# Pooling mixer: project first, pool by banded matmuls on TensorE; scale the gMLP mix on ScalarE

## The chip, the cores and the metric

The kernel runs on all 8 cores of one Trainium2 chip, and each core computes one prompt sequence and 16 of the 128 sample sequences; there is no traffic between the cores. The metric is the device time of the slowest core, in microseconds.

## The reference

It is one inference step of a four-layer trunk with a width of 1024, for 8 prompts of 2048 tokens and 128 single new tokens. Each layer has a mixer and a SwiGLU FFN (hidden width 2816), each fed by an RMS norm with shift and scale (adaLN) and added back through a gate. Layers 0 and 2 use a pooling mixer, layers 1 and 3 a chunked gMLP.

The pooling mixer cuts the 1024 channels into four groups of 256 with windows w = 2, 4, 8, 16:

```
pooled[t] = (sum of h[t-w+1 .. t]) / n - h[t]        # n = rows that exist, at most w
out       = ((pooled @ w_grp[g]) * scale) @ w_out    # w_grp: 256 x 256 for each group
```

For the sample tokens the earlier rows come from a history of 15 rows (`state_pool`). The last 15 rows of h are an output as well.

The gMLP mixer computes `u, v = h @ w_in`, normalises v over its channels (LayerNorm with g and b), mixes each chunk of 128 tokens by a lower triangular 128x128 matrix for each of 8 channel groups, adds a bias, multiplies by u and projects by `w_out`.

## The kernel before

Everything stays on chip. `xT` (f32), `hT` and `wk` (bf16) hold the activations with channels on the 128 partitions (8 tiles of channels) and tokens along the free dimension, in five blocks: four of 512 prompt tokens (blocks 0 to 3) and SB, the 16 sample tokens, which comes first in `ORDER` (L387). Weights come as 512 KB tiles into a ring of 8 slots (`wget_cols`, `wget_rows`), by DMAs on GpSimd's queue; input rows, history and outputs go by SyncE's queue. PSUM's eight banks are handed out in turn (`alloc_bank`).

Every instruction is recorded by a planner (`Plan.op`, L59): each engine executes its own in the order in which the code issues them, and each waits on semaphores for those that it depends on. Buffers are coarse: a `P.buf` is a whole tile. For a write the planner adds a wait for the last writer and for all readers, also where the last writer ran on the same engine (for TensorE alone these waits are left out, L78 to L84). Two ScalarE instructions that write one buffer so run one after the other's end.

`pipeline` (L377) runs stages over the blocks, shifted by one block per stage: in step s it issues stage 0 for block s, stage 1 for block s-1, and so on. After every step `step_pop` issues two tiles of the adaLN weights (TensorE: 16 matmuls of 17 columns each), as long as those of this layer are not done. For a pooling layer the stages are (L920): the stage before (loading and transposing x in layer 0, the last part of the FFN-down projection in layer 2), n1 (`norm_block`), `chain`, `grp`, `outp`, n2.

- `norm_block` (L517): ScalarE squares eight tiles into a ring of three, TensorE sums them with a matrix of ones, ScalarE makes the reciprocal root (Ln, Exp), VectorE multiplies eight tiles into `tmp`, ScalarE writes `hT` from them. For SB each column has three small VectorE operations and a cast.
- `chain` (L594): VectorE forms the sliding sums of each channel tile by doubling, in two halves of the arena (`R0a`, `R0b`, together also the staging area R0 for input rows), and writes sum/w - h to `wk`. For SB it loads the history into R1 twice (SyncE), TensorE sums it by a selection matrix, and `tok_major_out` turns the sample's h and sends it out through R1.
- `grp` (L639): for each 128 channels two matmuls of 512 columns with `w_grp`, and ScalarE writes the result times `pool_scale` back over `hT`.
- `outp` (`make_outproj`, L556): 64 matmuls of 512 columns per block from `hT`, and VectorE's `x_update`.

A gMLP layer runs (L924) the FFN-down stage, n1 and `v_stage`. For each tile of 128 tokens `vA` (L718) issues 32 matmuls, VectorE's statistics (two `bn_stats`, one `bn_aggr`), Ln and Exp on ScalarE, one small VectorE operation, and ScalarE's normalisation (128x1024, PSUM to bf16); then comes `vB` (L743) of the tile before: eight matmuls of 128 columns, and eight VectorE multiply-adds, one for each group:

```
STT(wk[:, g, tt * 128:(tt + 1) * 128], ps[:, bs_ + g // 4, (g % 4) * 128:(g % 4 + 1) * 128],
    cvcol("gmlp_ln_g", j * 8 + g), Cb[:, g * 128:(g + 1) * 128], ALU.mult, ALU.add,
    r=[PSB[bs_ + g // 4], bCOLV, bR1], w=[WK[g][b]])
```

Of the kernel before, what the change touches and what calls it, by code (L numbers as in the profile page):

```python
# [169 lines left out]
def build_program(cfg):  # L170
# [55 lines left out]
    def sb(name, shape, dt):  # L226
        return st.enter_context(nc.sbuf_tensor(name, list(shape), dt))
# [46 lines left out]
    bSCT = P.buf("scT")  # L274

# [113 lines left out]
    DMA("sync", cstt[:, :], cst[:, :], "init", w=[bCST])  # L389
    MEMSET(ones_m[:, :], 1.0 / 1024.0, [bONES])  # L390
# [198 lines left out]
    def make_pool(i):  # L589
        par = i % 2  # L590
        j = i // 2
        gst = {"slot": None, "gv": None, "done": 0}

        def chain(b):  # L594
            if b == SB:
                bk = alloc_bank()
                for tile in range(2):
                    DMA("sync", R1[0:120, :], sp[j, 8 * tile:8 * tile + 8].rearrange("b t d -> (b t) d"), "hist",
                        w=[bR1])
                    for c in range(8):  # L600
# [9 lines left out]
                return  # L610
            col0, n = blocks[b]
            hc0 = 16 + col0
            for c in range(8):
                wi = c // 2
                w = WINDOWS[wi]
                hrow = hT[:, c, :]
                rH = [H[c][b]] + ([H[c][b - 1]] if b > 0 else [])
                cur, bcur = R0a, bR0a
                oth, both = R0b, bR0b
                TT(cur[:, 1:528], hrow[:, hc0 - 15:hc0 + 512], hrow[:, hc0 - 16:hc0 + 511], ALU.add,  # L620
                   r=rH, w=[bcur])
                sh_ = 2
                while sh_ < w:
                    lo = 2 * sh_ - 1
                    TT(oth[:, lo:528], cur[:, lo:528], cur[:, lo - sh_:528 - sh_], ALU.add, r=[bcur], w=[both])
                    cur, oth = oth, cur
                    bcur, both = both, bcur
                    sh_ *= 2
                STT(wk[:, c, col0:col0 + n], cur[:, 16:528], 1.0 / w, hrow[:, hc0:hc0 + n], ALU.mult, ALU.subtract,
                    r=[bcur, H[c][b]], w=[WK[c][b]])  # L630
                if b == 0:
                    TT(cur[:, 16:32], cur[:, 16:32], rc[:, wi * 16:(wi + 1) * 16], ALU.mult,
                       r=[bcur, bCST], w=[bcur])
                    TT(wk[:, c, 0:16], cur[:, 16:32], hrow[:, 16:32], ALU.subtract,
                       r=[bcur, H[c][b]], w=[WK[c][b]])
            if b == NPB - 1:
                tok_major_out(hlast, bHLAST, lambda stage: (npp[j, :, :], stage[1:16, :]), R1, [bR1], "out_np")

        def grp(b):  # L639
            if gst["slot"] is None:  # L640
                s = slot_alloc()
                gv = wsl[:, s, :].rearrange("p (g k n) -> p g k n", g=4, k=2)
                for g in range(4):
                    DMA("gpsimd", gv[:, g, :, :], pool_w_grp[j, g].rearrange("(k p) n -> p k n", p=128),
                        "w%d" % s, w=[SLOT[s]])
                gst["slot"], gst["gv"] = s, gv
            s, gv = gst["slot"], gst["gv"]
            col0, n = blocks[b]
            for g in range(4):
                for oc in range(2):  # L650
                    ch = 2 * g + oc
                    bk = alloc_bank()
                    for k in range(2):
                        mm(ps[:, bk, 0:n], gv[:, g, k, oc * 128:(oc + 1) * 128], wk[:, 2 * g + k, col0:col0 + n],
                           k == 0, k == 1, r=[SLOT[s], WK[2 * g + k][b]], w=[PSB[bk]])
                    ACT(hT[:, ch, 16 + col0:16 + col0 + n], ps[:, bk, 0:n], AF.Identity,
                        r=[PSB[bk], bCOLV], w=[H[ch][b]], scale=cvcol("pool_scale", j * 8 + ch))
# [251 lines left out]
    for i in range(DEPTH):  # L909
# [44 lines left out]

_WNAMES = ("w_ada", "b_ada", "norm_mix", "norm_ffn", "norm_final", "pool_w_grp", "pool_scale", "pool_w_out",
# [6 lines left out]
def run(inputs, cfg, ncores):  # L962
# [6 lines left out]
    cstv = make_cst()  # L969
    xpr, xsm, spl = f(inputs["x_prompt"]), f(inputs["x_sample"]), f(inputs["state_pool"])  # L970
    cp, cs = f(inputs["c_prompt"]), f(inputs["c_sample"])
    in_maps = []
# [21 lines left out]
```

How the kernel before makes its waits and increments, by code:

```python
                def body(engine, e=e):  # L122
                    waited = {}
                    nwait = 0
                    for i, o in enumerate(self.ops[e]):
                        for t in o.deps:
                            if t[0] == "e":
                                name = "E_" + t[1]
                                val = cum[t[1]][t[2]]
                            else:
                                name = "D_" + t[1]
                                val = t[2] if t[2] is not None else self.dmacnt[t[1]]
                            if waited.get(name, 0) < val:
                                engine.wait_ge(sems[name], val)
                                waited[name] = val
                                nwait += 1
                        ins = o.fn(engine)
                        if o.dma is not None:
                            ins.then_inc(sems["D_" + o.dma], 16)
                        elif sig[e][i]:
                            ins.then_inc(sems["E_" + e], 1)
                    if e == "sync":
                        for sname in final_waits:
                            if sname in self.dmacnt:
                                engine.wait_ge(sems["D_" + sname], self.dmacnt[sname])
                    stats[e] = (len(self.ops[e]), nwait)
```

## Time and profile before

| | us |
|---|---|
| median of the two runs (3166.5, 3246.7) | 3206.6 |
| the profiled execution | 3165.5 |
| its span on the slowest core (the eight: 3149.9 to 3163.9) | 3163.9 |
| TensorE busy | 2666.4 (84%) |
| VectorE busy | 1334.2 (42%) |
| ScalarE busy | 763.9 (24%) |
| pooling mixer of layer 0, from the first block's norm on | 277 |
| pooling mixer of layer 2, likewise | 241 |
| v stage of layer 1, of layer 3 | 136, 136 |

Busy time is the time in which an engine had an instruction at work; an instruction that waits for a semaphore is not busy. The last three lines are stretches cut by hand in the timelines, from the first matmul after a norm's statistics to the last one of the stage. A timeline row gives the start, the length, the engine, the line of the code (a helper's line for most: L334 is `mm`, L337 `tr`, L345 `ACT`, L351 `VCOPY`, L354 `TT`, L364 `STT`), the operation with what it writes and reads, how many follow one another, and in brackets the idle time before it with what ended it.

### The profile page before, as it was taken

How to read it: one execution, taken by the hardware profiler on the slowest of the kernel's cores; microseconds unless marked ns; L12 is line 12 of the kernel's file. 1: busy time of each engine (PE TensorE's matmuls, PEld its weight loads, DVE VectorE, ACT ScalarE, POOL GpSimd, SP SyncE). 2: the span in 40 equal slices, each digit the busy share in tenths (PEclk: the TensorE clock that was granted, in tenths of full speed). 3: DMA queues.
4: the chain of work that ended last, by engine and by line, in shares of the span. 5: the costliest groups of instructions: out<-in, count | busy, mean ns of one | idle time of the engine just before them, and what ended most of it. 6: DMA issues, size and time to landing. Idle time of an engine off the chain costs nothing.

```text
span 3163.9 us, 46300 instructions; the slowest of 8 cores (3149.9 to 3163.9 us)
## 1 busy us (share of the span) xinstructions
PE 2666.4 (84%) x16075; PEld 1339.7 (42%) x16327; DVE 1334.2 (42%) x2818; ACT 763.9 (24%) x1444; POOL 226.0 (7%) x272
## 2 busy tenths in 40 slices
PE   1424799999978989999984589999977999999996
PEld 1312344444445434444441234444445544444444
DVE  1277423223376442423258642423256553322335
ACT  0333520110153151010143341010144133111023
POOL 2000000100000000010100000010100000000000
PEclk9757899999998999999986799999998999999998
DMA  9613343554412425452511125353621321222202
GB/s 152 124 34 51 51 54 54 63 78 54 61 22 34 54 30 78 54 74 40 74 21 21 21 33 74 45 74 50 87 28 22 47 33 28 27 41 41 34 2 107
DMA packets 247435, 164.02 MB, mean 52 GB/s; under 512 B 5219, under 2 KB 230939, under 8 KB 247178
## 3 DMA queue, kind: packets, MB, share of 16 engines
q0 software_dynamic: 238784, 137.38, 33.2%
q1 hardware_dynamic: 8426, 23.67, 2.5%
q8 instruction: 138, 2.26, 0.3%
q14 instruction: 87, 0.71, 0.1%
HBM read 289.55 MB, written 10.67 MB: 95 GB/s over the span
## 4 chain that ended last, share of the span: by engine, by line
PE 76%; DVE 11%; issue 5%; DMA 4%; ACT 4%; DVEq 0%; ACTq 0%; POOL 0%; SPq 0%; POOLq 0%
PE ps L334 74%; DVE arena L354 4%; DVE wk L364 2%; DMA wsl<-w_ada 2%; DVE tmp L364 2%; PE ps L337 2%; DMA arena<-xp 1%; ACT sq L345 1%; ACT rstd L345 1%; ACT hT L345 1%; DVE small L701 1%; DVE small L699 0%; ACT small L345 0%; DVEq L134 0%; DVE xT L364 0%
## 5 line engine op out<-in xcount | busy, mean ns | idle before, releaser
L334 PE MATMUL ps<-hT,wsl 128*128 128x512 bf16 (+1 forms) x8164 | 1493.7, 338 | 73.7 <-ACT hT L345 60.4
L334 PEld LDWEIGHTS ps<-hT,wsl 128*128 128x128 bf16 x8320 | 694.9, 98 | 856.2 <-issue 89.7
L334 PE MATMUL ps<-wk,wsl 128*128 128x512 bf16 (+1 forms) x4240 | 794.2, 343 | 86.2 <-DVE arena L351 47.0
L354 DVE TENSOR_TENSOR wk<-ps,sq 128x512 bf16<-128x512 f32 (+1 forms) x440 | 253.7, 587 | 957.4 <-PE ps L334 946.2
L345 ACT ACTIVATE sq<-ps 128x512 bf16<-128x512 f32 (+1 forms) x440 | 225.0, 514 | 1493.1 <-PE ps L334 1493.1
L334 PEld LDWEIGHTS ps<-wk,wsl 128*128 128x128 bf16 x4320 | 366.6, 99 | 500.3 <-issue 112.9
L364 DVE SCALAR_TENSOR_TENSOR xT<-ps,mod,xT 128x512 f32<-128x512 f32 x512 | 372.8, 748 | 340.9 <-PE ps L334 340.6
L345 ACT ACTIVATE sq<-xT 128x512 bf16<-128x512 f32 (+1 forms) x360 | 170.3, 537 | 400.8 <-PE ps L334 244.0
L364 DVE SCALAR_TENSOR_TENSOR tmp<-xT,Amod,rstd 128x512 f32<-128x512 f32 x256 | 173.2, 747 | 143.7 <-ACT rstd L345 143.3
L334 PE MATMUL ps<-sq,ones_m 128*128 128x512 bf16 (+1 forms) x344 | 119.0, 388 | 103.4 <-ACT sq L345 71.0
L345 ACT ACTIVATE hT<-tmp,mod 128x512 bf16<-128x512 f32 x256 | 172.2, 721 | 31.1 <-DVE tmp L364 31.1
L319 POOL DMA_DIRECT2D wsl<-w_ada x96 | 84.6, 889 | 949.5 <-PE ps L334 948.4
L334 PE MATMUL ps<-wsl,hT 128*128 128x256 bf16 (+1 forms) x1088 | 133.6, 284 | 0.0
L334 PEld LDWEIGHTS ps<-wsl,hT 128*128 128x128 bf16 (+1 forms) x1088 | 109.8, 102 | 17.9 <-issue 0.8
L337 PE MATMUL ps<-cstt,arena 128*128 128x128 f32 (+2 forms) x179 | 35.7, 368 | 94.2 <-DMA arena<-xp 67.4
L334 PEld LDWEIGHTS ps<-sq,ones_m 128*128 128x128 bf16 x360 | 35.3, 99 | 187.3 <-issue 174.8
L319 POOL DMA_DIRECT2D wsl<-ffn_w_gate x44 | 38.7, 879 | 903.9 <-PE ps L334 903.9
L334 PE MATMUL ps<-scT,wsl 128*128 128x17 bf16 x1536 | 49.2, 172 | 54.9 <-DMA wsl<-w_ada 30.5
L334 PEld LDWEIGHTS ps<-scT,wsl 128*128 128x128 bf16 x1536 | 47.5, 98 | 66.8 <-issue 56.6
L354 DVE TENSOR_TENSOR wk<-ps,wk 128x512 bf16<-128x512 f32 (+1 forms) x80 | 46.0, 586 | 68.9 <-PE ps L334 68.9
L354 DVE TENSOR_TENSOR arena<-arena 128x525 f32<-128x525 f32 (+2 forms) x96 | 67.5, 703 | 10.4 <-DVE arena L354 0.5
L337 PEld LDWEIGHTS ps<-cstt,arena 128*128 128x128 f32 (+2 forms) x179 | 29.8, 204 | 98.6 <-issue 98.5
(70 smaller groups left out, 888.9 us busy)
## 6 DMA issues: line engine op xcount, KB each, us to landing
wsl<-w_ada POOLq DMA_DIRECT2D x96, 512.0 KB, 11.6
wsl<-ffn_w_gate POOLq DMA_DIRECT2D x44, 512.0 KB, 7.4
wsl<-ffn_w_up POOLq DMA_DIRECT2D x44, 512.0 KB, 8.6
wsl<-ffn_w_down POOLq DMA_DIRECT2D x44, 512.0 KB, 7.4
arena<-xp SPq DMA_DIRECT2D x16, 512.0 KB, 6.5
wsl<-gmlp_w_in POOLq DMA_DIRECT2D x16, 512.0 KB, 9.3
yp<-arena SPq DMA_DIRECT2D x16, 512.0 KB, 2.6
wsl<-pool_w_out POOLq DMA_DIRECT2D x8, 512.0 KB, 8.1
```

The costliest lines, as they stand in the source:

```text
L319: P.op("gpsimd", lambda e: e.dma_start(out=dst, in_=src), w=[SLOT[s]], dma="w%d" % s)
L334: P.op("tensor", lambda e: e.matmul(out, lhsT, rhs, start=start, stop=stop), r=r, w=w)
L337: P.op("tensor", lambda e: e.transpose(out, in_, idn), r=r, w=w)
L345: P.op("scalar", lambda e: e.activation(out=out, in_=in_, func=func, **kw), r=r, w=w)
L354: P.op("vector", lambda e: e.tensor_tensor(out=out, in0=in0, in1=in1, op=op), r=r, w=w)
L364: P.op("vector", lambda e: e.scalar_tensor_tensor(out=out, in0=in0, scalar=scalar, in1=in1, op0=op0, op1=op1), r=r, w=w)
L701: P.op("vector", lambda e: e.bn_stats(out=small[0:npart, o + 6:o + 12], in_=ps[0:npart, bk + 1, :]), r=[PSB[bk + 1]], w=[bsm])
```

## The change

It does four things.

1. **Pooling mixer, prompt.** `chain` and `grp` become one stage, `zpool`. For each tile of 128 tokens `zA` projects h first: eight matmuls of 256 columns with tokens on the output partitions, and one ScalarE copy of 128x1024 from PSUM to one of three bf16 buffers in R2 and R3. `zB`, issued after the next tile's `zA`, pools: for each 128 channels one matmul with a banded 128x128 matrix and one with a 16-column matrix for the rows of the tile before, and per four channel tiles one VectorE copy to `wk`. The bands come as a new input `pmat` (128x1536), loaded once at the start on GpSimd's queue. `outp` reads `wk` instead of `hT`. There are five stages instead of six.
2. **Scales.** `pool_scale` is loaded into R1, spread over the partitions, and VectorE multiplies it into the weights (two operations of 128x1024) ahead of the sample's history load into the same R1. `get_w` does this at the sample block, which is the first. The sample block's own projection moves into `zpool`: after its pooled rows (`pl16`) sixteen matmuls of 16 columns and one VectorE copy to `wk`.
3. **gMLP.** In `vB` the eight VectorE multiply-adds become eight ScalarE scalings into the ring `tmp` (four share one buffer) and two VectorE additions of 128x512.
4. **Order.** `step_pop` is called before each step instead of after it, and the halves of R0 are cut at 512 instead of 528.

```diff
     def pipeline(stages, order, per_step=None):
         n = len(order)
         for step in range(n + len(stages) - 1):
+            if per_step is not None:
+                per_step()
             for k, stg_ in enumerate(stages):
...
-            if per_step is not None:
-                per_step()
...
+    DMA("gpsimd", pmat[:, :], pmat_d[:, :], "pm", w=[bPMAT])
...
+        zt = [R2[:, 0:512].bitcast(BF16), R2[:, 512:1024].bitcast(BF16), R3.bitcast(BF16)]
+        bzt = [[bR2a], [bR2b], [bR3]]
...
+        def get_w():
+            if gst["slot"] is None:
+                s = slot_alloc()
+                gv = wsl[:, s, :].rearrange("p (g k n) -> p g k n", g=4, k=2)
+                for g in range(4):
+                    DMA("gpsimd", gv[:, g, :, :], pool_w_grp[j, g].rearrange("(k p) n -> p k n", p=128),
+                        "w%d" % s, w=[SLOT[s]])
+                DMA("sync", R1, pool_scale[j].partition_broadcast(128), "pscale", w=[bR1])
+                for k in range(2):
+                    TT(gv[:, :, k, :], gv[:, :, k, :], R1.rearrange("p (g n) -> p g n", g=4), ALU.mult,
+                       r=[SLOT[s], bR1], w=[SLOT[s]])
+                gst["slot"], gst["gv"] = s, gv
+            return gst["slot"], gst["gv"]
+
+        def zA(tt):
+            s, gv = get_w()
...
+            bz = alloc_bank(2)
+            for g in range(4):
+                for k in range(2):
+                    mm(ps[:, bz + g // 2, (g % 2) * 256:(g % 2 + 1) * 256],
+                       hT[:, 2 * g + k, 16 + tt * 128:16 + (tt + 1) * 128], gv[:, g, k, :], k == 0, k == 1,
+                       r=[SLOT[s], H[2 * g + k][b]], w=[PSB[bz + g // 2]])
+            ACOPY(zt[zi].rearrange("p (a n) -> p a n", a=2), ps[:, bz:bz + 2, :],
+                  r=[PSB[bz], PSB[bz + 1]], w=bzt[zi])
+            return zi
+
+        def zB(tt, zi, zprev):
+            b = tt // 4
+            for quad in range(2):
+                bp = alloc_bank()
+                for ci in range(4):
+                    c = 4 * quad + ci
+                    wi = c // 2
+                    kind = 2 if tt == 0 else 0
+                    pa = pmat[:, (kind * 4 + wi) * 128:(kind * 4 + wi + 1) * 128]
+                    mm(ps[:, bp, ci * 128:(ci + 1) * 128], zt[zi][:, c * 128:(c + 1) * 128], pa, True, tt == 0,
+                       r=bzt[zi] + [bPMAT], w=[PSB[bp]])
+                    if tt > 0:
+                        pb = pmat[:, (4 + wi) * 128:(4 + wi) * 128 + 16]
+                        mm(ps[:, bp, ci * 128:ci * 128 + 16], zt[zprev][:, c * 128:(c + 1) * 128], pb, False, True,
+                           r=bzt[zprev] + [bPMAT], w=[PSB[bp]])
+                VCOPY(wk[:, 4 * quad:4 * quad + 4, tt * 128:(tt + 1) * 128],
+                      ps[:, bp, :].rearrange("p (c n) -> p c n", c=4),
+                      r=[PSB[bp]], w=[WK[c][b] for c in range(4 * quad, 4 * quad + 4)])
+
+        def zpool(b):
             if b == SB:
+                s, gv = get_w()
...
-                    STT(wk[:, c, SEQ:SEQ + NS], ps[:, bk, c * 16:(c + 1) * 16], 1.0 / w, t16[:, c, :],
-                        ALU.mult, ALU.add, r=[PSB[bk], bT16], w=[WK[c][SB]])
+                    STT(pl16[:, c, :], ps[:, bk, c * 16:(c + 1) * 16], 1.0 / w, t16[:, c, :],
+                        ALU.mult, ALU.add, r=[PSB[bk], bT16], w=[bPL16])
                 tok_major_out(hs32, bHS32, lambda stage: (nps[j, :, PB - 1, :], stage[0:16, :]), R1, [bR1], "out_ns")
...
+            else:
+                for tt in range(4 * b, 4 * b + 4):
+                    zi = zA(tt)
+                    if gst["pend"] is not None:
+                        zB(*gst["pend"])
+                    gst["pend"] = (tt, zi, gst["prev"])
+                    gst["prev"] = zi
+                if b == NPB - 1:
+                    zB(*gst["pend"])
...
+        outp = make_outproj(i, pool_w_out[j], lambda k, col0, n: wk[:, k, col0:col0 + n], WK, 2)
...
-                for g in range(8):
-                    STT(wk[:, g, tt * 128:(tt + 1) * 128], ps[:, bs_ + g // 4, (g % 4) * 128:(g % 4 + 1) * 128],
-                        cvcol("gmlp_ln_g", j * 8 + g), Cb[:, g * 128:(g + 1) * 128], ALU.mult, ALU.add,
-                        r=[PSB[bs_ + g // 4], bCOLV, bR1], w=[WK[g][b]])
+                for half in range(2):
+                    tq = nxt("tq", 3)
+                    for gl in range(4):
+                        g = 4 * half + gl
+                        ACT(tmp[:, tq, gl * 128:(gl + 1) * 128], ps[:, bs_ + half, gl * 128:(gl + 1) * 128],
+                            AF.Identity, r=[PSB[bs_ + half], bCOLV], w=[TMP[tq]],
+                            scale=cvcol("gmlp_ln_g", j * 8 + g))
+                    wb = [WK[c][b] for c in range(4 * half, 4 * half + 4)]
+                    TT(wk[:, 4 * half:4 * half + 4, tt * 128:(tt + 1) * 128],
+                       tmp[:, tq, :].rearrange("p (g n) -> p g n", g=4),
+                       Cb[:, half * 512:(half + 1) * 512].rearrange("p (g n) -> p g n", g=4), ALU.add,
+                       r=[TMP[tq], bR1], w=wb)
...
-            pipeline([prev_stage, n1, chain, grp, outp, n2], ORDER, per_step=step_pop)
+            pipeline([prev_stage, n1, zpool, outp, n2], ORDER, per_step=step_pop)
```

The removed body of `chain` and `grp` stands in the listing above.

## Rows read from the trace of the kernel before

**Rows 1.** Two stages: busy us (x count) of PE, PEld, DVE, ACT, POOL; clock, DMA, GB/s.

```profile
876.00:1012.00 136.00, 104.73 (x799) 75.02 (x803) 97.28 (x252) 68.63 (x116) 6.12 (x7) 0.90 0.15 19
1623.40:1864.40 241.00, 137.31 (x606) 61.66 (x617) 163.22 (x290) 103.20 (x192) 7.00 (x8) 0.75 0.17 25
```

**Rows 2.** TensorE's timeline, layer-2 pooling mixer: start, us, operation, count, wait before.

```profile
1609.56 10.30 PE L334 MATMUL ps<-wk,wsl 128*128 128x512 bf16 x47 [0.17 <-issue]
...
1623.37 3.23 PE L334 MATMUL ps<-cstt,arena 120*128 120x8 f32 x16
1630.93 3.55 PE L334 MATMUL ps<-cstt,arena 120*128 120x8 f32 x16 [4.34 <-DMA arena<-sp]
...
1785.74 1.86 PE L334 MATMUL ps<-wk,wsl 128*128 128x512 bf16 x4 [26.83 <-DVE arena L351]
1787.41 15.75 PE L334 MATMUL ps<-hT,wsl 128*128 128x512 bf16 x63
...
1834.08 13.97 PE L334 MATMUL ps<-hT,wsl 128*128 128x512 bf16 x63
...
1861.70 2.66 PE L334 MATMUL ps<-sq,ones_m 128*128 128x512 bf16 x5 [0.44 <-ACT sq L345]
```

**Rows 3.** TensorE's timeline, layer 0, from the adaLN loads to the last statistics.

```profile
58.74 0.58 PE L334 MATMUL ps<-scT,wsl 128*128 128x17 bf16 x16 [4.32 <-DMA wsl<-w_ada]
...
113.64 3.42 PE L334 MATMUL ps<-cstt,arena 120*128 120x8 f32 x16
...
153.52 3.70 PE L334 MATMUL ps<-sq,ones_m 128*128 128x512 bf16 x7 [1.07 <-ACT sq L345]
...
194.76 3.65 PE L337 MATMUL ps<-cstt,arena 128*128 128x128 f32 x16 [26.56 <-DMA arena<-xp]
...
203.40 3.70 PE L334 MATMUL ps<-sq,ones_m 128*128 128x512 bf16 x7 [1.07 <-ACT sq L345]
...
386.80 4.12 PE L334 MATMUL ps<-sq,ones_m 128*128 128x512 bf16 x8 [8.65 <-ACT sq L345]
```

**Rows 4.** ScalarE's and VectorE's timelines, layer 2, around the first norm and the history.

```profile
1617.38 1.67 ACT L345 ACTIVATE sq<-xT 128x512 bf16<-128x512 f32 x3
...
1625.86 5.36 ACT L345 ACTIVATE hT<-tmp,mod 128x512 bf16<-128x512 f32 x8 [0.95 <-DVE tmp L364]
...
1625.02 5.39 DVE L364 SCALAR_TENSOR_TENSOR tmp<-xT,Amod,rstd 128x512 f32<-128x512 f32 x8 [2.55 <-ACT rstd L345]
...
1638.95 1.21 DVE L351 COPY arena<-ps 16x1024 f32<-16x1024 f32 x1
```

**Rows 5.** ScalarE's timeline, two gMLP tiles at the stage's own pace.

```profile
980.71 0.29 ACT L345 ACTIVATE small<-small,epsc 128x1 f32<-128x1 f32 x1 [2.53 <-DVE small L703]
981.09 0.20 ACT L345 ACTIVATE small<-small 128x1 f32<-128x1 f32 x1
981.77 1.20 ACT L345 ACTIVATE arena<-ps,small 128x1024 bf16<-128x1024 f32 x1 [0.47 <-DVE small L360]
985.50 0.29 ACT L345 ACTIVATE small<-small,epsc 128x1 f32<-128x1 f32 x1 [2.53 <-DVE small L703]
```

**Rows 6.** VectorE's timeline, the same two tiles.

```profile
981.53 2.15 DVE L364 SCALAR_TENSOR_TENSOR wk<-ps,colv,arena 128x128 bf16<-128x128 f32 x8
983.60 0.69 DVE L699 BATCH_NORM_STATS2 small<-ps 128x6 f32<-128x512 f32 x1
```

**Rows 7.** TensorE's timeline, the same stage.

```profile
993.25 3.66 PE L334 MATMUL ps<-wsl,hT 128*128 128x256 bf16 x32
997.59 0.61 PE L334 MATMUL ps<-arena 128*128 128x128 bf16 x8 [0.69 <-DVE wk L364]
```

**Rows 8.** Groups by line and form: busy us, mean ns, idle before and releaser.

```profile
L345 ACT ACTIVATE hT<-tmp,mod 128x512 bf16<-128x512 f32 x256 | 172.2, 721 | 31.1 <-DVE tmp L364 31.1
...
L345 ACT ACTIVATE hT<-ps,colv 128x512 bf16<-128x512 f32 x64 | 42.3, 688 | 92.6 <-DVE arena L354 66.6 <-PE ps L334 26.0
...
L345 ACT ACTIVATE hT<-ps,colv 128x16 bf16<-128x16 f32 x16 | 2.8, 284 | 0.0
```

More of the change, by code:

```diff
@@ L194, in build_program @@
     cst = din("cst", [128, NCST])
+    pmat_d = din("pmat", [128, 12 * 128])
     w_ada = din("w_ada", [DEPTH, D, 6 * D])
@@ L252, in build_program @@
     epsc = sb("epsc", [128, 1], F32)
+    pmat = sb("pmat_sb", [128, 12 * 128], BF16)
+    pl16 = sb("pl16", [128, 8, 16], BF16)
     ps = st.enter_context(nc.psum_tensor("ps", [128, 8, 512], F32))
-    R0a = arena[:, 0:528]
-    R0b = arena[:, 528:1056]
+    R0a = arena[:, 0:512]
+    R0b = arena[:, 512:1056]
     R0 = arena[:, 0:1024]
@@ L274, in build_program @@
     bSCT = P.buf("scT")
+    bPMAT = P.buf("pmat")
+    bPL16 = P.buf("pl16")
     X = [[P.buf("x", c, b) for b in range(NB)] for c in range(8)]
@@ L591, in make_pool @@
         j = i // 2
-        gst = {"slot": None, "gv": None, "done": 0}
-        def chain(b):
+        zt = [R2[:, 0:512].bitcast(BF16), R2[:, 512:1024].bitcast(BF16), R3.bitcast(BF16)]
+        bzt = [[bR2a], [bR2b], [bR3]]
+        gst = {"slot": None, "gv": None, "done": 0, "zi": 0, "pend": None, "prev": None}
+        def get_w():
[11 more added lines that the diff above has]
+            return gst["slot"], gst["gv"]
@@ new lines, in zA @@
+        def zA(tt):
+            s, gv = get_w()
+            b = tt // 4
+            zi = gst["zi"] % 3
+            gst["zi"] += 1
+            bz = alloc_bank(2)
[7 more added lines that the diff above has]
+            return zi
@@ new lines, in zB @@
+        def zB(tt, zi, zprev):
+            b = tt // 4
+            for quad in range(2):
[14 more added lines that the diff above has]
+                      r=[PSB[bp]], w=[WK[c][b] for c in range(4 * quad, 4 * quad + 4)])
@@ L611, in chain @@
[L611 to L642, printed above, removed]
-                for g in range(4):
[L644 to L657, printed above, removed]
@@ new lines, in zpool @@
+                bk = alloc_bank()
+                for g in range(4):
+                    for oc in range(2):
+                        ch = 2 * g + oc
+                        for k in range(2):
+                            mm(ps[:, bk, ch * 16:(ch + 1) * 16], gv[:, g, k, oc * 128:(oc + 1) * 128],
+                               pl16[:, 2 * g + k, :], k == 0, k == 1, r=[SLOT[s], bPL16], w=[PSB[bk]])
+                VCOPY(wk[:, :, SEQ:SEQ + NS], ps[:, bk, 0:128].rearrange("p (c n) -> p c n", c=8),
+                      r=[PSB[bk]], w=[WK[c][SB] for c in range(8)])
+            else:
[7 more added lines that the diff above has]
+                    zB(*gst["pend"])
+                    gst["pend"] = None
+                    tok_major_out(hlast, bHLAST, lambda stage: (npp[j, :, :], stage[1:16, :]), R1, [bR1], "out_np")
@@ L952, in make_cst, with make_pmat @@
     return c
+def make_pmat():
+    m = np.zeros((128, 12 * 128), np.float32)
+    s_ = np.arange(128)[:, None]
+    t_ = np.arange(128)[None, :]
+    for wi, w in enumerate(WINDOWS):
+        pa = ((s_ <= t_) & (s_ > t_ - w)).astype(np.float32) / w - (s_ == t_).astype(np.float32)
+        pb = (s_ >= 129 + t_ - w).astype(np.float32) / w
+        n_t = np.minimum(t_ + 1, w).astype(np.float32)
+        pa0 = ((s_ <= t_) & (s_ > t_ - w)).astype(np.float32) / n_t - (s_ == t_).astype(np.float32)
+        m[:, (0 + wi) * 128:(0 + wi + 1) * 128] = pa
+        m[:, (4 + wi) * 128:(4 + wi + 1) * 128] = pb
+        m[:, (8 + wi) * 128:(8 + wi + 1) * 128] = pa0
+    return m
 _WNAMES = ("w_ada", "b_ada", "norm_mix", "norm_ffn", "norm_final", "pool_w_grp", "pool_scale", "pool_w_out",
@@ L969, in run @@
     cstv = make_cst()
+    pmatv = make_pmat()
     xpr, xsm, spl = f(inputs["x_prompt"]), f(inputs["x_sample"]), f(inputs["state_pool"])
@@ L979, in run @@
         m["cst"] = cstv
+        m["pmat"] = pmatv
         in_maps.append(m)
```

8 lines of the change are left out of this document (3 added, 5 removed).

## The prediction

> **What bounds the kernel now.** I first read busy time by stage [rows 1]. In the stretch of the layer-2 pooling mixer TensorE works 137 of 241 us at a mean granted clock of 0.75, VectorE 163 us; in the v stage of the first gMLP layer VectorE works 97 of 136 us. The FFN stretches in between are all TensorE and the diff leaves them alone. So the change is decided in two pooling and two v stages.
>
> Then the timeline of TensorE in the layer-2 pooling mixer [rows 2]: it waits up to 26.8 us for VectorE, because one block's sliding sums (25 to 27 us on VectorE) stand ahead of everything else VectorE owes to TensorE. In layer 0 [rows 3] the same sums hold the half of the arena into which input rows are loaded, and TensorE waits 26.6 us for that load.
>
> Last, one gMLP tile on ScalarE and VectorE [rows 5, 6]. From one Ln on ScalarE (980.71) to the next (985.50) are 4.79 us: Ln, Exp, a small VectorE step, the 1.20 us normalisation, while VectorE does eight multiply-adds (2.15 us) and then the next tile's statistics. TensorE waits 0.69 us per tile for VectorE [rows 7]. This loop sets the stage's pace.
>
> **Part 1, the pooling mixers.** I walk the steps of the software pipeline from the end of the first prompt block's norm statistics (1623.4, 113.6) to the end of the last statistics (1864.4, 390.9).
>
> Prices. Statistics: 3.3 us (2.66 for five of eight in [rows 2]). Norm tail: from 1623.4 until ScalarE's last of eight activations (1625.86 + 5.36) 7.8 us; VectorE's half ends at 1630.4, 7.0 us after [rows 4]. Projection of a tile (eight 256-column matmuls): a quarter of the 3.66 us for 32, 0.92 us. Its eviction on ScalarE is 128x1024: at most the 1.20 us of [rows 5]; I take 1.1. The bands of one tile are eight 128-column matmuls (0.61 us, [rows 7]) and eight of 16 columns, which no row here shows in this form: between nothing extra and the same again, 0.61 to 1.2; I take 1.1, since each has its own weight load. Output projection: 13.97 us unhindered, 15.75 after a long wait [rows 2]; I take 14.5. FFN-down block: 10.3 us, 12 after a wait.
>
> Step 2 gets worse. The sample block now also loads the scales into R1 and multiplies the weights by them; the history load into R1 has to wait for that. VectorE is free for it at +7.0 us; two 128x1024 multiplies take 2.4 us (twice the 1.21 us of the 16x1024 copy in [rows 4]); a history load lands 4.4 us after R1 is free (4.34 us idle at 1630.93); 3.5 us matmuls, 4.4 us the second load, 3.5 us matmuls, then 4.4 us of sixteen small VectorE operations (1634.48 until the copy at 1638.95) and 1.2 us of projection: 30.8 us, where before TensorE had the history done after 11.1 (1634.48) and eight transposes to go. SyncE's queue is blocked as long, with the next input load behind it.
>
> After that, layer 2: step 3, down 12 + 3.3 + tail 7.8 + eviction 1.1 + rest of the bands 5.2 (three bands, two projections) + sample projection 2.9 = 32.3. The eviction stands on ScalarE behind the norm's eight activations, so TensorE waits 5 to 6 us in each such step. Step 4: 10.6 + 3.3 + 7.8 + 1.1 + 5.4 + 14.5 + 1.2 = 43.9. Step 5: squares behind the sample's casts 7.8 us (1609.56 to 1617.38), 4.3 and 0.7 more for the squares: 12.8; tail 9.4 (eight more small activations), 1.1, 5.4, 14.5, 3.3 = 46.5. Step 6: 7.8 + 1.1 + 9.5 + 14.5 + 3.3 = 36.2. From the start of the last output projection nothing changes: 1834.08 to 1864.4, 30.3. Sum 220 against 241: **-21 us**. Beside this lies VectorE, with five groups of eight at 5.4 us in a full step ([rows 4]), the band evictions (eight of about 0.69 us, where the sums took 25 to 27 us) among them, and ScalarE with as much.
>
> Layer 0: there the start is later. Step_pop moves ahead of each step, so two more adaLN weight tiles come before the first rows, at 4.4 us per load (4.32 us wait, [rows 3]), and the new matrix of 0.79 MB stands first in POOL's queue, three quarters of such a load, 3.3 us: +12 at most, nothing at least, as the loads share bandwidth anyway; I take +10. To the end of block 1's statistics: before 43.6 us (113.6 to 157.2), after 14 more, for the history: 57.6. Then 7.8 + 1.1 + 5.2 + 2.9; transposes and statistics of block 3, 13.3 (194.76 to 206.9 and two adaLN tiles), without the 26.6 us wait; 14.4; 14.5; 2.2; step 5 50.8 (the sample's scale columns besides); step 6 37.2; the end 30.3 as above: 237 against 277, with the later start **-30 us**. Together -51 us. Bounds: -80 (waits half as long) to -20 (the low clock lasts through each block after a wait).
>
> **Part 2, the gMLP edit.** Eight VectorE multiply-adds per tile become eight ScalarE scalings of 128x128 and two VectorE additions. For the scaling the rows give 284 ns at 16 columns and 688 at 512 [rows 8]; on the line between, 375. The four of a half write one buffer, and the planner makes each wait for the last: Ln ends at 981.00 and Exp starts at 981.09 [rows 5], 0.09 us. A half takes 4 x 0.375 + 3 x 0.09 = 1.77 us.
>
> The loop then goes in series: Ln to the normalisation 1.06; until ScalarE is free 1.11; two halves 3.48; the second addition 0.76 (as the 0.69 us statistics over 512 columns in [rows 6], and a hand-over); only then, VectorE being in order, the next tile's statistics, and 1.9 us later (983.60 to 985.50) the next Ln: 8.2 us against 4.79, +3.4 us. Where is it on the path? At the third block's norm 4.8 us are left (the FFN-down update hides the rest); then three tiles and the squares of the last norm, which queue behind the scalings: 13.6; then seven tiles, 23.8. So +42 us per layer, **+84 us**. Bounds: 284 ns gives a loop of 7.5 and +67; 688 ns gives 10.7 and +146. TensorE needs 4.1 us per tile, and at the lower clock level some 8, just inside the loop.
>
> A page of the Trainium skill (ScalarE: Activation LUTs, What ACT_TABLE_LOAD costs) says that an activation with a pointer operand takes about 280 ns and 0.833 ns per column, 387 at 128, and that back-to-back ones overlap by 93 ns; the first agrees with the line between the rows, the second is rival A.
>
> **Sum.** The profiled execution took 3165.5 us (span 3163.9): 3165.5 - 51 + 84 = **3198 us**. The median of the two runs, 3206.6, is the mean of 3166.5 and 3246.7; the sum starts from the lower level. A measurement here tells about 2% from no change, 63 us.
>
> **Rivals.** A, the scalings overlap: eight activations of 721 ns in 5.36 us overlap by 0.06 each [rows 4, 8]. Spaced at 0.315 us all eight take 2.6, the loop 7.2, +60 us in all: 3175 us. Against it: the one shared buffer per half. By the skill's 93 ns it would be a few us less. Chance 0.15.
>
> B, each engine only pays its own work: VectorE needs 3.2 us per tile, ScalarE 5.4, TensorE 4.1, so the loop is 5.4, +15 us in all, and with the pooling at -51 the time is 3130 us; with pooling at its lower bound 3100. For it: no engine is full. Against it: the order of issue, by which the next statistics follow the second addition. Chance 0.08.
>
> C, slower: the new 5 to 6 us waits of TensorE in front of the bands send its clock to 1.2 GHz, and the output projections behind them run there. One at half speed costs 14 us more; eight of them, half of the way at that level, +56: 3254 us. It decides from 4 us lost per projection, 3230. For it: mean clock 0.75 in the stage already. Against it: after 26.8 us of waiting the projection still took 15.75. The skill (TensorE: Matmul & The Clock Gate, HAM oscillation) warns of waits between bursts, each burst then beginning slow; here the granted clock of 0.75 agrees that such waits cost some of it. Chance 0.17.
>
> **How the numbers follow.** My forecast has 0.60: 3198 us, its own range 3170 to 3230. The range takes in A, most of B, and C up to about its middle: 3135 to 3250. Faster by over 2% needs B and the lower bound of pooling: 0.07. Slower by over 2%: C, and the forecast's upper part, where a scaling is dearer than 375 ns: 0.20. Within 2%: 0.73.
>
> **What would show it.** Right: ScalarE Ln to Ln about 8 us per tile at the end of the v stage, the stage 42 us longer than its 136; scalings near 0.37 us with gaps of 0.09; pooling stretch of layer 2 about 220 us; TensorE waits twice for the history in step 2, then 5 to 6 us for the projected tile's eviction in each step; layer 0's wait of 26.6 us for input rows gone. Wrong: a loop under 7 us, which turns the sign; pooling stretches under 190 us, which would mean that the norm tail was hidden; output projections over 18 us, which is C; a first-row load more than 15 us later.

## The result and the profile after

The changed kernel takes 3187.4 us (median of 11 runs); the kernel before took 3166.2 beside it (10 runs). The ratio is 1.0075, with a 95% interval of 1.0059 to 1.009: 21 us slower by the medians (19 to 28 by the interval), inside the 2% band. In some runs of these kernels the cores of one die, or of both, ran at a lower clock and the time came out longer; the ratios leave those runs out, and a lowest time is quoted where they move the median.

The profiled execution took 3198.1 us (span 3196.6, core 2). TensorE is busy for 2735.8 us, VectorE for 1198.4 (1334.2 before), ScalarE for 837.3 (763.9).

First the two stretches that answer to [rows 1], in the same columns: the v stage of the first gMLP layer, 178.5 us for 136.0, and the pooling mixer of layer 2, 215.8 for 241.0.

```profile
851.10:1029.60 178.50, 114.84 (x810) 79.92 (x810) 85.92 (x161) 107.43 (x230) 6.12 (x7) 0.82 0.17 22
1638.50:1854.30 215.80, 144.05 (x927) 80.06 (x928) 107.35 (x197) 96.30 (x168) 6.99 (x8) 0.81 0.20 30
```

In the v stage no engine is busy for more than two thirds of the time: the stage got longer while VectorE got lighter (97.3 to 85.9 us). That fits a loop whose parts run one after the other; the rows of one tile below show it.

TensorE's timeline in the pooling mixer of layer 2, as in [rows 2]:

```profile
1636.03 2.46 PE L339 MATMUL ps<-sq,ones_m 128*128 128x512 bf16 x5 [0.44 <-ACT sq L350]
1652.77 3.56 PE L339 MATMUL ps<-cstt,arena 120*128 120x8 f32 x16 [14.28 <-DMA arena<-sp]
1660.18 3.56 PE L339 MATMUL ps<-cstt,arena 120*128 120x8 f32 x16 [3.86 <-DMA arena<-sp]
...
1668.52 0.58 PE L339 MATMUL ps<-pl,wsl 128*128 128x16 bf16 x16 [3.07 <-DVE pl L369]
1668.95 12.63 PE L339 MATMUL ps<-wk,wsl 128*128 128x512 bf16 x48
...
1694.08 1.01 PE L339 MATMUL ps<-pmat_sb,arena 128*128 128x128 bf16 x8 [7.22 <-ACT arena L353]
...
1723.55 1.21 PE L339 MATMUL ps<-pmat_sb,arena 128*128 128x128 bf16 x16 [6.46 <-ACT arena L353]
1729.12 13.97 PE L339 MATMUL ps<-wk,wsl 128*128 128x512 bf16 x64
```

The wait of 26.8 us for the sums is gone. In its place stand the two history waits of step 2 (30.5 us from the statistics' end at 1638.49 to the next block's down projection at 1668.95) and, once in each of four steps, 6.5 to 7.7 us for the projected tile's eviction. VectorE's part of step 2, as in [rows 4]: the norm, then the two multiplies of the scales into the weights, behind which the history load must wait.

```profile
1640.10 5.39 DVE L369 SCALAR_TENSOR_TENSOR tmp<-xT,Amod,rstd 128x512 f32<-128x512 f32 x8 [2.54 <-ACT rstd L350]
1645.40 2.55 DVE L359 TENSOR_TENSOR wsl<-wsl,arena 128x1024 bf16<-128x1024 bf16 x2
```

TensorE in layer 0, as in [rows 3]: the 26.6 us in front of the last block's transposes are 0.19, with 5.15 for the second half of the rows.

```profile
116.98 4.01 PE L339 MATMUL ps<-sq,ones_m 128*128 128x512 bf16 x8 [0.55 <-ACT sq L350]
134.82 3.55 PE L339 MATMUL ps<-cstt,arena 120*128 120x8 f32 x16 [13.83 <-DMA arena<-sp]
...
196.42 3.64 PE L342 MATMUL ps<-cstt,arena 128*128 128x128 f32 x16 [0.19 <-DVE t16b L359]
205.21 1.94 PE L342 MATMUL ps<-cstt,arena 128*128 128x128 f32 x8 [5.15 <-DMA arena<-xp]
...
228.20 16.96 PE L339 MATMUL ps<-wk,wsl 128*128 128x512 bf16 x64
```

Then one gMLP tile on ScalarE and VectorE, as in [rows 5, 6]. From Ln (1001.81) to Ln (1009.96) are 8.15 us, where it was 4.79. Read it as a chain: the eight scalings end at 1007.35 (1003.97 + 3.38), the second addition begins at 1007.45, the next tile's statistics at 1008.06, Ln at 1009.96.

```profile
1001.81 0.29 ACT L350 ACTIVATE small<-small,epsc 128x1 f32<-128x1 f32 x1 [2.61 <-DVE small L732]
...
1002.87 1.21 ACT L350 ACTIVATE arena<-ps,small 128x1024 bf16<-128x1024 f32 x1 [0.47 <-DVE small L365]
1003.97 3.38 ACT L350 ACTIVATE tmp<-ps,colv 128x128 f32<-128x128 f32 x8
1009.96 0.29 ACT L350 ACTIVATE small<-small,epsc 128x1 f32<-128x1 f32 x1 [2.61 <-DVE small L732]
```

```profile
1005.81 0.69 DVE L359 TENSOR_TENSOR wk<-tmp,arena 128x512 bf16<-128x512 f32 x1 [3.10 <-ACT tmp L350]
1007.45 0.69 DVE L359 TENSOR_TENSOR wk<-tmp,arena 128x512 bf16<-128x512 f32 x1 [0.95 <-ACT tmp L350]
1008.06 0.69 DVE L728 BATCH_NORM_STATS2 small<-ps 128x6 f32<-128x512 f32 x1
```

The groups by form, as in [rows 8] (busy us, mean ns, idle before): VectorE stands for 125.1 us behind the scalings, over 64 additions.

```profile
L350 ACT ACTIVATE tmp<-ps,colv 128x128 f32<-128x128 f32 x256 | 90.2, 366 | 17.8
L359 DVE TENSOR_TENSOR wk<-tmp,arena 128x512 bf16<-128x512 f32 x64 | 44.3, 693 | 125.1 <-ACT tmp L350 125.1
```

### The profile page after: what moved, and what is told of

Same layout as the page of the kernel before. It is cut to its first block, busy times and chain, and to the rows that moved or that the text cites. A ratio compares the mean times of both kernels' runs of the same rounds, so it can differ in the third digit from the quotient of the medians.

```text
span 3196.6 us, 47639 instructions; the slowest of 8 cores (3177.2 to 3196.6 us)
## 1 busy us (share of the span) xinstructions
PE 2735.8 (86%) x16951; PEld 1389.0 (43%) x16951; DVE 1198.4 (37%) x2440; ACT 837.3 (26%) x1652; POOL 226.6 (7%) x273
## 4 chain that ended last, share of the span: by engine, by line
PE 78%; ACT 7%; issue 5%; DMA 5%; DVE 5%; DVEq 0%; ACTq 0%; POOL 0%; SPq 0%; POOLq 0%
PE ps L339 76%; ACT tmp L350 2%; DMA wsl<-w_ada 2%; DMA arena<-xp 2%; PE ps L342 2%; DVE tmp L369 1%; ACT hT L350 1%; ACT sq L350 1%; ACT rstd L350 1%; DVE small L730 1%; DVE small L728 1%; DMA arena<-sp 0%; ACT small L350 0%; ACT arena L353 0%; DMA yp<-arena 0%
## 5 line engine op out<-in xcount | busy, mean ns | idle before, releaser
L339 PE MATMUL ps<-hT,wsl 128*128 128x512 bf16 (+1 forms) x7680 | 1377.8, 338 | 0.0
L339 PEld LDWEIGHTS ps<-hT,wsl 128*128 128x128 bf16 x7680 | 638.7, 98 | 722.1 <-issue 15.5
L339 PE MATMUL ps<-wk,wsl 128*128 128x512 bf16 (+1 forms) x4800 | 892.1, 345 | 15.9 <-DVE t16b L359 8.8
L339 PEld LDWEIGHTS ps<-wk,wsl 128*128 128x128 bf16 x4800 | 407.0, 99 | 485.7 <-issue 80.1
L339 PE MATMUL ps<-wsl,hT 128*128 128x256 bf16 (+1 forms) x1344 | 189.2, 305 | 0.0
L339 PEld LDWEIGHTS ps<-wsl,hT 128*128 128x128 bf16 (+1 forms) x1344 | 144.0, 109 | 31.2 <-issue 1.2
L339 PE MATMUL ps<-arena 128*128 128x128 bf16 x256 | 24.3, 251 | 83.1 <-ACT arena L350 67.7
L350 ACT ACTIVATE tmp<-ps,colv 128x128 f32<-128x128 f32 x256 | 90.2, 366 | 17.8
L359 DVE TENSOR_TENSOR wk<-tmp,arena 128x512 bf16<-128x512 f32 x64 | 44.3, 693 | 125.1 <-ACT tmp L350 125.1
L339 PE MATMUL ps<-pmat_sb,arena 128*128 128x128 bf16 x496 | 32.6, 222 | 53.3 <-ACT arena L353 48.2
```

The costliest lines, as they stand in the source:

```text
L339: P.op("tensor", lambda e: e.matmul(out, lhsT, rhs, start=start, stop=stop), r=r, w=w)
L350: P.op("scalar", lambda e: e.activation(out=out, in_=in_, func=func, **kw), r=r, w=w)
L359: P.op("vector", lambda e: e.tensor_tensor(out=out, in0=in0, in1=in1, op=op), r=r, w=w)
```

## The experiments

The first four ran beside runs of the kernel before at 3166.5 us, the next four at 3168.5, the last at 3162.0.

### The gMLP edit alone

```diff
 # kernel before, with vB of the changed kernel
-                    STT(wk[:, g, ...], ps[...], cvcol("gmlp_ln_g", j * 8 + g), Cb[...], ...)
+                    (eight ACT scalings into tmp, two TT additions)
```

> The kernel before with the gMLP edit alone (eight ScalarE scalings and two VectorE additions per tile), pooling as before. Theory 1 (the edit puts ScalarE and VectorE in series and costs 42 us in each v stage, whatever the pooling does): 3166 + 85 = 3251 us, the loop from Ln to Ln 8.16 us instead of 4.79. Theory 2 (the v stages only became slow through what the new pooling stage leaves behind, its clock or its order): 3166 us, within 10.

Measured: 3280.8 us, 3256.7 at its lowest; ratio 1.0334 (1.0264 to 1.0404). ScalarE's timeline has the same loop of 8.15 us:

```profile
1014.01 0.29 ACT L345 ACTIVATE small<-small,epsc 128x1 f32<-128x1 f32 x1 [2.61 <-DVE small L703]
...
1016.18 3.37 ACT L345 ACTIVATE tmp<-ps,colv 128x128 f32<-128x128 f32 x8
1022.16 0.29 ACT L345 ACTIVATE small<-small,epsc 128x1 f32<-128x1 f32 x1 [2.61 <-DVE small L703]
```

The gMLP edit is the loss: 90 us by the lowest run, 106 by the ratio. From the first block's norm statistics to the last ones' the two gMLP layers take 42 and 44 us longer here (mean of the eight cores), and 42 and 43 in the changed kernel; that is the steadier figure.

### The pooling edit alone

```diff
 # changed kernel, with vB of the kernel before
-                    (eight ACT scalings into tmp, two TT additions)
+                    STT(wk[:, g, ...], ps[...], cvcol("gmlp_ln_g", j * 8 + g), Cb[...], ...)
```

> The changed kernel with the eight VectorE multiply-adds put back in the gMLP layers; all of the pooling edit stays. Theory 1 (two independent effects that add up): 3187 - 85 = 3103 us, 2% faster than before. Theory 2 (the gMLP edit costs little by itself): 3170 to 3187 us.

Measured: 3133.1 us, 3097.2 at its lowest, which is 69 under the kernel before; the spread leaves no ratio. Span by span, the mean of the eight cores is 67 us shorter in the profiled execution. The two edits add up, as theory 1 has it: -69 + 90 = +21, which is what the change as a whole measures. That this comes out to the microsecond is luck, as two runs of either edit can lie 30 us apart (3097.2 and 3126.8, 3265.8 and 3295.8).

### Four buffers instead of one per half

```diff
-    TMP = [P.buf("tmp", q) for q in range(3)]
+    TMP4 = [[P.buf("tmp", q, k) for k in range(4)] for q in range(3)]
-                            AF.Identity, r=[...], w=[TMP[tq]],
+                            AF.Identity, r=[...], w=[TMP4[tq][gl]],
```

> The changed kernel, but each of the four scalings of a half owns its quarter of the buffer for the planner, so that none waits for the last one's end. Theory 1 (the waits at the shared buffer are part of the loop): the eight scalings shrink from 3.38 us to 7 x 0.27 + 0.37 = 2.3 us, the loop from 8.16 to 7.1, 12.4 tiles of each layer on the path: 3187 - 27 = 3160 us. Theory 2 (scalings do not overlap anyway, or the loop is set elsewhere): 3187 us.

Measured: 3153.1 us, ratio 0.9955 (0.994 to 0.9969), 34 us under the changed kernel. On ScalarE the eight scalings take 2.17 us for 3.38, and the loop is 6.94:

```profile
988.86 0.29 ACT L350 ACTIVATE small<-small,epsc 128x1 f32<-128x1 f32 x1 [2.61 <-DVE small L732]
...
991.02 2.17 ACT L350 ACTIVATE tmp<-ps,colv 128x128 f32<-128x128 f32 x8
995.80 0.29 ACT L350 ACTIVATE small<-small,epsc 128x1 f32<-128x1 f32 x1 [2.61 <-DVE small L732]
```

So the waits among the scalings of one half cost 1.2 us per tile, all of it on the path. This is rival A's loop (7.2 forecast): its price was right, its condition is not met by the change, since four scalings share a buffer.

### The additions after the next statistics

```diff
 # vB keeps its two additions for later; vA issues them behind its own statistics
+                def late(adds=adds, tt=tt, b=b):
+                    for half, tq in adds:
+                        TT(wk[:, 4 * half:4 * half + 4, ...], tmp[:, tq, :]..., Cb[...], ALU.add, ...)
...
             rs_ap, nb_ap = ln_stats(bk, npart, vq)
+            run_late()
```

> The changed kernel, but within a block the two VectorE additions of a tile are issued behind the next tile's statistics instead of ahead of them; ScalarE's work and its waits stay. Theory 1 (the order of issue makes the loop: statistics wait for additions, these for scalings, these for the normalisation): inside a block the loop falls from 8.16 to 1.06 + 1.11 + 3.38 + 0.1 = 5.7 us, at the end of each block it stays, so some three quarters of 12.4 tiles per layer gain 2.5 us: 3187 - 46 = 3141 us. Theory 2 (the amount of ScalarE work is the cost, whatever the order): 3187 us, within 8.

Measured: 3135.3 us, 3125.6 at its lowest; ratio 0.9889 (0.9852 to 0.9927). The loop is 5.44 to 5.71 us, and ScalarE has no gap left in front of Ln:

```profile
971.03 0.28 ACT L350 ACTIVATE small<-small,epsc 128x1 f32<-128x1 f32 x1
...
973.18 3.38 ACT L350 ACTIVATE tmp<-ps,colv 128x128 f32<-128x128 f32 x8
976.47 0.28 ACT L350 ACTIVATE small<-small,epsc 128x1 f32<-128x1 f32 x1
```

With the scalings as dear as ever, 2.4 to 2.7 us of the loop go by order alone. What is left inside a block is ScalarE's own work (5.4 us in rival B). At the end of a block, where the additions still stand ahead, the loop is 8.15 us as before. Together this makes the version 28 us slower than the pooling edit alone, where the sum for rival B has 15.

### The history in R2

```diff
-                    DMA("sync", R1[0:120, :], sp[...], "hist", w=[bR1])
+                    DMA("sync", R2[0:120, :], sp[...], "hist", w=bR2)
```

This and the next two are made from the pooling edit alone (3097).

> The changed pooling mixers with the old eight multiply-adds in the gMLP (as in the run of the pooling edit alone, 3097 us at its lowest), and one thing more: the sample history is loaded into R2, which is free at that time, and no longer into R1 behind the pool scales. Theory 1 (the chain scales, weights, history load that I put at 30.8 us is on the path in both pooling layers): the first history wait of TensorE in step 2 (14.3 us in layer 2, 13.8 in layer 0) goes nearly whole, 10 to 14 us per layer, time about 3072. Rival (step 2 was hidden: the next block's rows, the norm or the order of SyncE's queue would have held the step as long): the wait turns up again as another one, 3090 to 3100.

Measured: 3070.0 us at its lowest and 3071.0 in a second run (the median of all five is 3418.9), 27 less. TensorE in layer 2 finds the first history in place:

```profile
1568.12 2.70 PE L339 MATMUL ps<-cstt,arena 120*128 120x8 f32 x16
1575.19 3.56 PE L339 MATMUL ps<-cstt,arena 120*128 120x8 f32 x16 [4.37 <-DMA arena<-sp]
```

Nothing took the wait's place: the chain of scales, weights and history was on the path in both pooling layers, 13 us in layer 0 and 15 in layer 2 (mean of the eight cores).

### The pooling stage ahead of the norm

```diff
-            pipeline([prev_stage, n1, zpool, outp, n2], ORDER, per_step=step_pop)
+            pipeline([prev_stage, n1, zpool, outp, n2], ORDER, per_step=step_pop, issue=(0, 2, 1, 3, 4))
```

> As the run of the pooling edit alone (3097), but within each step of the pooling pipeline the pooling stage is issued ahead of the norm of the next block, so that ScalarE's eviction of the projected tile no longer stands behind the norm's eight activations. Theory 1 (what is left in the pooling stage is the series of norm and bands: TensorE waits 6.5 to 7.7 us for the eviction four times per layer, and the norm's own latency would then run beside the bands): the four waits shrink to about 1 us each, 5 to 6 us x 4 x 2 layers = 40 to 48 less, time about 3050; the wait for the sample's pooled rows, at the history, stays. Rival (the latency of the norm is only moved: the squares now queue behind the evictions, TensorE waits for them in front of the statistics): 3090 to 3100.

Measured: 3056.9 us, ratio 0.9652 (0.9621 to 0.9683), 40 less than 3097. The first bands wait 0.48 us instead of 7.22, and the statistics, now issued after the bands, wait 1.2:

```profile
1600.14 0.61 PE L339 MATMUL ps<-pmat_sb,arena 128*128 128x128 bf16 x8 [0.48 <-ACT arena L353]
...
1601.46 0.80 PE L339 MATMUL ps<-pmat_sb,arena 128*128 128x128 bf16 x16
...
1604.98 4.01 PE L339 MATMUL ps<-sq,ones_m 128*128 128x512 bf16 x8 [1.20 <-ACT sq L350]
...
1662.74 1.21 PE L339 MATMUL ps<-pmat_sb,arena 128*128 128x128 bf16 x16 [5.61 <-DVE wk L356]
...
1699.93 1.21 PE L339 MATMUL ps<-pmat_sb,arena 128*128 128x128 bf16 x16 [6.65 <-ACT arena L353]
```

The waits were a matter of who stands first on ScalarE. Two of the four went, not all four as theory 1 had it, so that the 40 us lie in its range partly by luck: in layer 2 the wait in front of the last block's statistics went from 7.7 to 1.2 us and the first history wait from 14 to 9.66 as well, and a new one of 5.64 us for VectorE came up behind the sample's output projection. In front of the last block's bands the norm in the way is now that of the step before, the one ahead of the FFN, as ScalarE's timeline shows: the evictions at 1698.69 follow its eight activations. The 5.6 us in the third block lie, in the same way, behind the small operations of the sample's second norm.

```profile
1693.42 5.36 ACT L350 ACTIVATE hT<-tmp,mod 128x512 bf16<-128x512 f32 x8 [1.02 <-DVE tmp L369]
1698.69 1.91 ACT L353 CAST arena<-ps 128x1024 bf16<-128x1024 f32 x2
```

### step_pop after the step again

```diff
         for step in range(n + len(stages) - 1):
-            if per_step is not None:
-                per_step()
             for k, stg_ in enumerate(stages):
                 ...
+            if per_step is not None:
+                per_step()
```

> As the run of the pooling edit alone (3097), but the two adaLN tiles are issued after each step, as before the change. The first block's statistics of layer 0 end 7.5 us later in the changed kernel than in the one before. Theory 1 (the later start comes of the two adaLN tiles that stand ahead of the first rows): statistics of layer 0 about 6 us earlier, time 3089 to 3093. Rival (it comes of the band matrix at the head of the queue, or the tiles are only loaded later at the same cost): no change of the end, 3095 to 3100.

Measured: 3101.5 us, 3098.7 at its lowest: no gain. On core 0 the first block's statistics end at 108.5 instead of 119.5 us, but layer 0's FFN begins at 356.7 instead of 357.7. Of the 11 us some 2 are given back at the second block's input rows (a wait of 14.56 us, 12.30 in the same place of the pooling edit alone), and some 8 between 234 and 255 us, where TensorE waits 7.66 us for an adaLN tile and then 2.1, 2.3 and 3.9; the pooling edit alone waits there 7.7 us for VectorE and 1.6:

```profile
154.29 3.65 PE L342 MATMUL ps<-cstt,arena 128*128 128x128 f32 x16 [14.56 <-DMA arena<-xp]
...
243.09 0.58 PE L339 MATMUL ps<-scT,wsl 128*128 128x17 bf16 x16 [7.66 <-DMA wsl<-w_ada]
```

The later start does come from step_pop, as I had it (the band matrix still stands first in the queue here), but it costs nothing, because loads and small work that come later take it back.

### Both pooling edits

The history in R2 and the pooling stage ahead of the norm, with the old multiply-adds.

> The pooling edit with the old multiply-adds, the history in R2 and the pooling stage issued ahead of the norm, all in one. If the waits that the two runs before take away lie one behind the other on the path, their gains add up: 3097 - 25 - 44 = about 3028. If they share a cover (the pooled sample rows then come up in front of the bands of the first block, and only one of the two edits shows), about 3050. If neither is on the path, 3095.

Measured: 3042.3 us, 3038.3 at its lowest; ratio 0.9592 (0.9564 to 0.9621). Of the 67 us that the two edits take off apart, 55 are left by the median and 59 by the lowest run: they add up in the main. With the pooling stage first, the history wait of layer 2 had already been 9.66 us instead of 14, so the two share some 10. This version is faster than both kernels, by 4.1% against the one before.

### The multiply-adds in VectorE's idle time

```diff
 # on top of both pooling edits, in ln_stats
         rsqrt_act(small[...], ...)
+        if mid is not None:
+            mid()          # vB of the tile before: mix and multiply-adds
         TS(small[...], ..., -1.0, ALU.mult, ALU.mult, ...)
```

> The run with all pooling edits (3042 us, 3038 at its lowest; gMLP with the old multiply-adds), and in the v stage the eight multiply-adds of the tile before issued on VectorE between this tile's bn_aggr and the small operation that follows Exp, where VectorE stood idle 0.79 us per tile. Theory 1 (VectorE's own order makes the loop of 4.79 us): the loop falls to TensorE's 4.1 us per tile, about 0.7 us x 12 tiles x 2 layers = 17 less, time about 3023. Rival (the 0.79 us only move: the normalisation now comes 1.4 us later, and with it the mix and the multiply-adds of the next tile): loop stays 4.7 to 4.9, time 3038 to 3042.

Measured: 3048.0 us, ratio 0.9638 (0.9617 to 0.9659): 6 us worse than without it, which neither theory had. The two runs were taken on different chips, but the traces bear it out: the v stage is 139.7 us for 136.4, and the two gMLP layers are 3 and 4 us longer on the mean of the cores. At the stage's end ScalarE's Ln to Ln is 4.38 and 4.84, 4.61 on average, so the loop did get shorter there, by 0.18 us; but the normalisation begins 2.23 us behind Ln, where it was 1.06.

```profile
932.15 0.29 ACT L350 ACTIVATE small<-small,epsc 128x1 f32<-128x1 f32 x1 [1.26 <-DVE small L733]
...
934.38 1.21 ACT L350 ACTIVATE arena<-ps,small 128x1024 bf16<-128x1024 f32 x1 [1.64 <-DVE small L365]
936.53 0.29 ACT L350 ACTIVATE small<-small,epsc 128x1 f32<-128x1 f32 x1 [0.95 <-DVE small L733]
...
941.37 0.29 ACT L350 ACTIVATE small<-small,epsc 128x1 f32<-128x1 f32 x1 [1.25 <-DVE small L733]
```

Where TensorE has nothing left to do but a mix that needs this normalisation, the 1.2 us are paid in full. That is so at the first tile of the second and third block, where the normalisation already stands behind the norm's activations (waits of 4.96 and 4.14 us for 3.79 and 3.02), and at the stage's end, where the last mix begins 3.68 us behind the last Ln for 2.52. Second block and end, first here, then in the run with both pooling edits:

```profile
883.43 1.01 PE L339 MATMUL ps<-arena 128*128 128x128 bf16 x8 [4.96 <-ACT arena L350]
...
949.43 0.63 PE L339 MATMUL ps<-arena 128*128 128x128 bf16 x8 [3.77 <-ACT arena L350]
```

```profile
878.67 0.96 PE L339 MATMUL ps<-arena 128*128 128x128 bf16 x8 [3.79 <-ACT arena L350]
...
942.94 1.01 PE L339 MATMUL ps<-arena 128*128 128x128 bf16 x8 [4.18 <-DVE wk L369]
```

## Why the prediction was right, and where it was not

**The whole.** The sum was +33 on 3165.5; measured is +21 on 3166.2, slower and within 2%, but 12 us less than summed: the gMLP term came out some 4 us dearer, the pooling term 16 to 18 us cheaper. Beside the median of 3206.6 us of the two runs shown, 3198 reads like a small gain, and read so it had the wrong sign. It was none: the later runs put the level before at 3166, from which the sum starts.

**The gMLP term** (+84) was right in mechanism and size. The loop came out at 8.15 us (8.2 in the sum), the v stage 42.5 us longer (42), a scaling at 0.366 us (0.375). Its parts, measured: 1.06 to the normalisation, 1.10 until ScalarE is free, 3.38 for the scalings (3.48 in the sum), 0.71 for the second addition, 1.90 to the next Ln. The parts as the prediction lists them add up to 8.3, not 8.2; the difference is worth 2 to 3 us in all. The separate runs give +88 (changed kernel against the pooling edit alone, by their lowest runs, 3184.9 and 3097.2) and +90. A page of the Trainium skill (ScalarE: Activation LUTs, What ACT_TABLE_LOAD costs) gives about 280 ns and 0.833 ns per column for such an activation, by estimate 387 ns at 128 columns, and 93 ns of overlap back to back. Measured are 366 ns, and with own buffers 392, eight in 2.17 us, 0.25 apart, an overlap of about 0.14 us; so the trace agrees on the first within 6%, and the overlap is half as large again.

**The pooling term** (-51) is the step that failed, by its size: the pooling edit alone is 69 us under the kernel before, inside the bounds of -80 to -20. Its traces, cut at the ends of the norm statistics, show where (us against the kernel before; core 0 is the slowest core of both):

| | forecast | core 0 | mean of the eight cores |
|---|---|---|---|
| start, to the first block's statistics | +10 | +5.7 | +3.9 |
| pooling mixer of layer 0 | -40 | -38.8 | -37.9 |
| FFN of layer 0 | 0 | -8.2 | -5.0 |
| pooling mixer of layer 2 | -21 | -24.9 | -25.0 |
| all the rest | 0 | -2.2 | -3.0 |
| together | -51 | -68.3 | -67.1 |

The two pooling mixers were right in mechanism. In layer 2 (241.0 to 216.1 us) step 2 took 30.5 us for 30.8, and both history waits are there; the eviction waits were 6.5 to 7.7 us, not 5 to 6, the projections 13.97, not 14.5, and a tile's bands 0.80 to 1.26, not 1.1. In layer 0 the stage came out near its sum, and only the later start was sized too dear; by the run with step_pop after the step it is not worth anything. What failed most is a term put at nothing: the prediction says that the FFN stretches are all TensorE and that the diff leaves them alone. The FFN of layer 0 got 8 us shorter on core 0. There TensorE of the kernel before stands once for 4.59 us, ended by "issue", which means that the profile shows nothing that it waited for; right behind it the granted clock is 0.50:

```profile
697.15 55.05 PE L334 MATMUL ps<-wk,wsl 128*128 128x512 bf16 x238 [4.59 <-issue]
```

```profile
697.00:702.00 5.00, 4.85 (x12) 1.72 (x12) 0.75 (x1) 0.00 (x0) 0.00 (x0) 0.50 1.29 176
```

In the two traces with the old pooling stage (the kernel before and the gMLP edit alone) eight of the sixteen cores stand at this same place, for 4.3 to 6.2 us; in the nine traces with the new stage none of 72 cores does. So the gain goes with the pooling edit, though the edit takes no work out of this stretch. What TensorE waits for there stays open.

**The rivals.** A and B were priced by loops that exist, and had the wrong condition for this change, as the prediction argued against them. Own buffers give A's loop (7.2 forecast, 6.94 measured) and cost 56 us over the pooling edit alone, 60 in the sum. Another order of issue gives B's (5.4 forecast, 5.44 to 5.71 measured); that the time agrees too (3130 and 3125.6) is luck, since it cost 28 us and not 15, while the pooling term was off by 18 the other way. C did not decide. In layer 2 the projections ran at a granted clock of 1.00, 2.4 GHz, right behind waits of 6.5 us; in layer 0 of the profiled core they ran at 0.81, between the two levels, and took 16.96 us, 3.0 more each. These are the windows of two projections, layer 0 and layer 2:

```profile
228.20:245.10 16.90, 16.90 (x72) 7.06 (x70) 6.50 (x9) 0.96 (x4) 0.00 (x0) 0.81 0.00 1
...
1729.10:1743.10 14.00, 14.00 (x72) 6.41 (x69) 6.54 (x9) 1.01 (x4) 0.00 (x0) 1.00 0.00 1
```

Four of them make 12 us, which is about what this execution (3198.1) lies over the median. The new waits are not the cause. The level lasts on into the unbroken work of the FFN, as the same core's windows show, and cores 2 and 3 have it together as their upper level, from 228 to 389 us, while cores 0 and 1 run at 1.00 or 0.50. In the run of the gMLP edit alone, whose pooling stage is the old one, the same two cores have it from 258 to 419 us. What sets it is open.

```profile
370.00:388.00 18.00, 18.00 (x94) 7.80 (x91) 8.28 (x14) 10.48 (x17) 0.00 (x0) 0.81 0.00 0
390.00:400.00 10.00, 10.00 (x48) 4.58 (x47) 2.08 (x3) 1.51 (x3) 0.00 (x0) 1.00 0.01 2
```

## What to carry to other kernels

Before work goes from a busy engine to an idle one, write down the loop that it will stand in, from one repeated instruction to the next: here 85.9 us of VectorE work took 178.5 us, because scaling, addition and the next tile's statistics stood in series. In a software pipeline, the order of issue inside one step is a resource of its own: the same stages issued in another order, and one load put into another buffer, were worth 55 us, more than twice what the change cost. And a wait is only worth its length where nothing else has to pass in the meantime: 11 us of earlier start gave nothing, while two waits for a history load gave all of their 27 us.

## What the runs showed of the hardware

- Eight 128-column and eight 16-column band matmuls of a tile take 0.80 us in a row at the full granted clock (forecast 1.1, bounds 0.61 to 1.2): the 16-column ones, each with its own weight load, cost about 0.2 us for eight (0.61 for the eight of 128 columns alone). Right behind a wait of 6 to 8 us a tile's bands take 1.21.
- ScalarE's scaling of 128x128 takes 366 ns. Eight of them take 3.38 us where four share a buffer and 2.17 us with own buffers: a wait for the own engine's last write, which six of the eight have, cost 0.2 us each.
- The upper level of the granted clock can be 0.81 on two cores for 161 us, where their neighbours have 1.00: cores 2 and 3 of the changed kernel from 228 to 389 us, and of the gMLP edit alone from 258 to 419 us. A projection of 64 matmuls takes 16.96 us there for 13.97.
- TensorE can stand for 4.3 to 6.2 us in the middle of an FFN with nothing in the profile that it waits for: at one place of layer 0 on eight of sixteen cores with the old pooling stage, on none of 72 with the new one.
